# Gate and down products of a mixture-of-experts block, in two 256-column halves

### Which function is being tuned?

```python
def expert_block(args):
    tok, wb, e = args
    xb = xt_pad[tok]
    gate, up = jnp.split(xb @ w_gu[e], 2, axis=-1)      # w_gu[e]: 1024 x (512 + 512)
    yb = (jax.nn.silu(gate) * up) @ w_down[e]           # w_down[e]: 512 x 1024
    return yb.astype(f32) * wb[:, None]
```

### What was edited?

Gate is made as two passes over all eight slices of k, each for 256 of its 512 columns; in place of 24 matmuls of 512 columns there are 48 of 256. The first pass of an expert's first block waits for the weight pieces, the second for none. Down is made as two passes over its four slices of k, each for half of the columns of both banks. Sizes, buffers, semaphores and all that the other engines do stay.

```diff
-                    for k in range(KC):
-                        if first and piece_of(k, gate_c) is not None:
-                            pe.wait_ge(w_split, NP * e + piece_of(k, gate_c) + 1)
-                        last = mm3(pe, ps_g[:, :], xT_hi[:, k, :], xT_lo[:, k, :], w_hi[:, k, 0:DE],
-                                   w_lo[:, k, 0:DE], k == 0, k == KC - 1)
+                    for a in range(2):
+                        c = slice(a * HE, (a + 1) * HE)
+                        for k in range(KC):
+                            if first and a == 0 and piece_of(k, gate_c) is not None:
+                                pe.wait_ge(w_split, NP * e + piece_of(k, gate_c) + 1)
+                            last = mm3(pe, ps_g[:, c], xT_hi[:, k, :], xT_lo[:, k, :], w_hi[:, k, c],
+                                       w_lo[:, k, c], k == 0, k == KC - 1)
                     last.then_inc(gate_done, 1)
...
-                    for k in range(KD):
-                        if first:
-                            pe.wait_ge(w_split, NP * e + DP + k + 1)
-                        if k % 2 == 0:
-                            pe.wait_ge(h_lo, 2 * b + k // 2 + 1)
-                        for h in range(2):
-                            c = slice(h * 512, h * 512 + 512)
-                            last = mm3(pe, ps_y[:, c], hT_hi[:, k, :], hT_lo[:, k, :], w_hi[:, KC + k, c],
-                                       w_lo[:, KC + k, c], k == 0, k == KD - 1)
+                    for a in range(2):
+                        for k in range(KD):
+                            if first and a == 0:
+                                pe.wait_ge(w_split, NP * e + DP + k + 1)
+                            if a == 0 and k % 2 == 0:
+                                pe.wait_ge(h_lo, 2 * b + k // 2 + 1)
+                            for h in range(2):
+                                c = slice(h * 512 + a * 256, h * 512 + a * 256 + 256)
+                                last = mm3(pe, ps_y[:, c], hT_hi[:, k, :], hT_lo[:, k, :], w_hi[:, KC + k, c],
+                                           w_lo[:, KC + k, c], k == 0, k == KD - 1)
                     last.then_inc(down_done, 1)
```

### What does the profiler show before the change?

One profiled execution on the slowest core, in us unless ns is written; L12 is line 12 of the kernel. 1 busy time (PEld: TensorE's weight loads), 2 busy tenths in 40 slices (PEclk: granted clock), 3 DMA queues, 4 the chain that ended last, 5 costly groups with the idle time before them and its releaser, 6 DMA issues. The chain is left out here.

```text
span 2311.3 us, 33486 instructions
## 1 busy us (share of the span) xinstructions
PE 1954.6 (85%) x10314; PEld 1651.5 (71%) x10315; DVE 1269.0 (55%) x2064; ACT 1027.9 (44%) x1882; POOL 196.9 (9%) x203
## 2 busy tenths in 40 slices
PE   5999998689999476767999589999999999999800
PEld 4888887467777376766888468788888888888700
DVE  5232231475777355554333578856546866665677
ACT  5333332455565233333222167755545756564500
POOL 0000000100000000000000011111010111111143
PEclk9999999799999678778999689999999999999955
DMA  6344432532332678774444269977565986777587
GB/s 209 109 155 153 163 145 104 132 128 79 96 113 87 153 200 218 195 223 140 145 145 178 104 247 370 356 295 284 202 263 209 370 346 230 296 299 272 203 280 270
DMA packets 224181, 471.98 MB, mean 204 GB/s; under 512 B 30000, under 2 KB 108096, under 8 KB 224144
## 3 DMA queue, kind: packets, MB, share of 16 engines
q1 hardware_dynamic: 195744, 367.20, 46.5%
q0 software_dynamic: 17312, 63.97, 7.9%
q10 hardware_dynamic: 11088, 40.38, 4.3%
HBM read 349.14 MB, written 122.34 MB: 204 GB/s over the span
## 5 line engine op out<-in xcount | busy, mean ns | idle before, releaser
L1858 DVE TENSOR_TENSOR we_lo<-w_stage,we_hi 128x1024 fp32r<-128x1024 f32 (+1 forms) x416 | 451.0, 1137 | 47.1 <-ACT we_hi L1793 41.8
L1793 ACT ACTIVATE we_hi<-w_stage 128x1024 fp32r<-128x1024 f32 (+1 forms) x416 | 377.8, 992 | 49.4 <-DMA w_stage<-in_w_gu_dram 49.3
L65 PE MATMUL ps_u<-wt_hi,xT_hi 128*128 128x512 f32 x512 | 202.7, 396 | 9.2 <-DVE wt_lo L311 9.2
L65 PE MATMUL pe_u<-we_hi,xe_hi 128*128 128x256 f32 x720 | 203.2, 282 | 3.5 <-DVE we_lo L1858 3.5
L65 PE MATMUL pc_u<-xc_hi,wc_hi 128*128 128x512 f32 (+1 forms) x416 | 168.6, 405 | 42.2 <-DVE wc_lo L713 37.5
L67 PE MATMUL ps_u<-wt_hi,xT_lo 128*128 128x512 f32 x512 | 201.0, 393 | 0.0
L66 PE MATMUL ps_u<-wt_lo,xT_hi 128*128 128x512 f32 x512 | 200.8, 392 | 0.0
L66 PE MATMUL pe_u<-we_lo,xe_hi 128*128 128x256 f32 x720 | 199.7, 277 | 0.0
L67 PE MATMUL pe_u<-we_hi,xe_lo 128*128 128x256 f32 x720 | 199.7, 277 | 0.0
L67 PE MATMUL pc_u<-xc_hi,wc_lo 128*128 128x512 f32 (+1 forms) x416 | 165.7, 398 | 0.0
L66 PE MATMUL pc_u<-xc_lo,wc_hi 128*128 128x512 f32 (+1 forms) x416 | 165.2, 397 | 0.0
(11 more groups left out here) (289 smaller groups left out, 3824.7 us busy)
## 6 DMA issues: line engine op xcount, KB each, us to landing
w_stage<-in_w_gu_dram SPq DMA_DIRECT2D x256, 512.0 KB, 9.0
w_stage<-in_w_down_dram SPq DMA_DIRECT2D x128, 512.0 KB, 11.7
s_ys<-ysb ACTq DMA_DIRECT2D x45, 512.0 KB, 8.1
s_ys<-zero_y POOLq DMA_DIRECT2D x16, 1024.0 KB, 5.3
s_kR<-res SPq DMA_DIRECT2D x40, 256.0 KB, 2.4
r_kr<-s_kR SPq DMA_DIRECT2D x16, 640.0 KB, 11.6
x_in<-in_x_dram SPq DMA_DIRECT2D x16, 512.0 KB, 3.8
wt_stage<-in_w_in_dram SPq DMA_DIRECT2D x32, 256.0 KB, 4.4
```

The source lines that it names most:

```text
L65: pe.matmul(out, ah, bh, start=first, stop=False)
L1793: act.activation(w_hi[:, k, c], w_stage[:, k, c], ACT.Copy).then_inc(w_hid, 1)
L1858: dve.tensor_tensor(w_lo[:, k, c], w_stage[:, k, c], w_hi[:, k, c].bitcast(F32), ALU.subtract).then_inc(w_split, 1)
```

### How fast was the old version?

| what | value |
|---|---|
| median of three runs | 2313.03 us |
| span of the profiled execution | 2311.3 us |
| PE busy, whole span | 1954.6 us (85%) |
| DVE busy / ACT busy, whole span | 1269.0 us (55%) / 1027.9 us (44%) |
| 1600 to 1700 us: PE busy, DMA share, granted clock | 100.00 us, 0.67, 1.00 |
| 1400 to 1500 us: PE busy, DMA share, granted clock | 94.42 us, 0.96, 1.00 |
| weight split on DVE, L1858 | 416 operations, 1137 ns each |
| weight split on ACT, L1793 | 416 operations, 992 ns each |

### What was expected?

TensorE was taken to bound the expert phase, DMA only some runs of single-block experts. The terms 13.4 - 3.7 - 2.7 gave about 7 us net saved, so 2306 us, range 2298 to 2317.

### What happened to the run time?

The kernel now needs 0.70% more time.

The kernel got slower: 2325.1 us median of six runs (2322.06 to 2331.69) against 2311.96 us (2304.4 to 2318.07), ratio 1.0070 with a 95% interval of 1.0047 to 1.0092. The execution profiled after took 2331.69 us, span 2330.1 us. It is the longest of the six, so what is summed from its trace comes to 19 us where the medians differ by 13.

A forecast was written before the change was run, and what follows sets the result against it.

The forecast's parts named there:

- The change turns each 512-column matmul into such a pair and saves about 6.2 ns: Gate and down: 233 ns for a 512-column matmul against 227 ns for two of 256, 0.30 us saved a block.
- the term of 13.4 us: Gate and down: the gross saving, 48 x 6.2 ns = 0.30 us a block, over 45 blocks.
- what counts is the start-to-start time: TensorE's matmuls overlap, so their cost is start to start, not listed duration: 233 ns for each gate matmul of 512 columns.
- A first half that asks for all weight slices sooner: Gate: its first half asks for all eight weight slices in 2.7 us instead of 5.6.
- No gain where DMA sets the pace: Blocks paced by the next expert's weights, and the one ahead of each run, give back nothing: 12 or 13 blocks, 3.7 us.
- a lag paid at the end of such a run: After DMA-paced runs: about 0.9 us lost, hidden while DMA sets the pace, paid some three times: 2.7 us.
- The strongest way to a slower kernel: Gate's first half: VectorE's splits late by about 1 us in all 32 experts, 32 us lost against 10 gained, 2335 us.

### Why was the prediction wrong?

**The outcome.** The prediction was 2306 us, 7 us faster, and the range ended at 2317; the kernel took 2325.1 us, 0.7% more. The main cause is the down product. With down alone in halves the kernel took 2328.4 us against 2315.5 (ratio 1.0068, the whole loss); with gate alone, 2316.3 (1.0002). In blocks 9 to 44, down alone cost 10.7 us, as the whole change did, and gate alone gave back 0.5.

Down loses at two places, of about the same size in the trace. The first is the step to the next expert, which needs 2.36 us of branches and register loads; these run while issued matmuls are worked off. With wide matmuls 13 were left, worth 3.16 us; with narrow ones 17 were left, worth 2.0 us, and TensorE stood still for about 0.39 us at each change of expert, 11.0 us in 28 of them. The second is the wait for weight pieces in the middle of down, 0.42 us in a first block, about 11.8 us in 28 of them. With each slice of k finished in both halves before the next, which removes the second, the ratio fell from 1.0070 to 1.0041, and the intervals overlap. With the last six matmuls of each block wide again as well, the idle time at the step was gone too and the ratio was 0.9989. About a third of that last gain (5.6 of 16.7 us in the traces) lies in blocks 0 to 8, where one of two long branches was missing.

**"The change turns each 512-column matmul into such a pair and saves about 6.2 ns": the size was too large.** Gate of a block behind an expert's first fell from 5.60 to 5.44 us, 6.7 ns a matmul. But a product of narrow matmuls ran at one of two paces, about 113.3 or 117.8 ns from start to start, and the up product from which the saving was taken was at the fast one. At the slow one a pair costs 235.6 ns against 233.3. In the changed kernel gate of 14 of 28 first blocks (blocks 4 to 44) and down of 11 of the 13 later blocks ran at the slow pace. With the mean distances of gate and down in first and later blocks, waits left out (115.9, 113.3, 114.8 and 117.2 ns), the term of 13.4 us comes to an estimated 5.8 us.

**Reading the pace from inside a product ("what counts is the start-to-start time"): the step that failed.** It was applied to a block's end, where matmuls also hide the control code, and that place was put at nothing. The trace of before held both numbers: the branch started 3.16 us before gate and the control code took 2.36 us. The margin was 0.8 us, and halving the width took 1.1 us.

**A first half that asks for all weight slices sooner: seen for gate, missed for down.** The prediction worked out what the first half of gate meets and never did so for down, which has the same order of loops and its own weight pieces. There the last piece was ready 2.45 us into down; it had been asked for at 4.2 us and was now asked for at 2.2. From its start to the next gate, down of first blocks took 6.22 us against 5.68. With both halves of a slice made before the next slice, which asks at the old times, it took 5.80 us. In gate the effect was real and small: with gate alone in halves, the first blocks' gate took 5.97 us against 5.72.

**No gain where DMA sets the pace, and a lag paid at the end of such a run: wrong in sign.** The six blocks 3 to 8 took 115.7 us, not 121.4. The likely reason is that the delays ahead of them let the weights get ahead; between 1420 and 2170 us ScalarE's waits for weights from DMA fell from 43.1 to 22.2 us. These stretches paid back some of the loss.

**The strongest way to a slower kernel** had 1 us lost at the gate of every expert, 2335 us. The side was right, the place was not: in the changed kernel the first blocks' gate took 5.70 us against 5.72.

**What was not thought of: the code itself.** The PE instructions grew by 2160 matmuls and as many weight loads executed, and the code in memory with them: 18 instruction packets of 16 KB fetched in place of 16. The branch over the inner loop took 2.5 and 6.3 us for experts 0 and 1 in place of 0.35, the clock fell from 2.4 to 1.2 GHz after that idle time, and blocks 0 to 2 took 70.7 us instead of 56.6. The Trainium skill says in "Runtime: NRT & Kernel Launch", section "Instruction fetch mechanics", that a taken branch whose target isn't in the pages held forces a fetch before execution goes on; the trace agrees in kind, with packets of 16,384 bytes fetched in both stalls. In the kernel before, such packets came 1.3 and 3.8 us after the start of the same two branches, and neither branch was long. From the third expert on the same branch took 0.2 us. In net time this is the smaller part, but not a small one: blocks 0 to 8 took 8.4 us more and blocks 9 to 44 took 10.7 us more. The kernel with gate alone in halves had branches of 4.6 and 4.3 us and still stood at 1.0002, as the DMA-set blocks behind gave 5.6 of 9.4 us back. A kernel with halves only in the 13 later blocks had them too and took 2325.7 us against 2315.5. That they depend on the length of the jumped code alone is false: with halves only in the first blocks, where that code was as short as before, two branches took 2.3 and 3.3 us. What decides is open.

### What carries over to other kernels?

When matmuls are cut narrower, look at what follows the last of them: branches and register loads of the queue are hidden by the time, not the number, of the matmuls issued ahead. Keep the last few before such a place wide, or read in the trace of before how long ahead of the next product the branch starts. And when an order of loops is turned so that a first pass runs over all slices, recompute for every product when each piece is asked for, against when its maker is done.

### What did the runs show of the hardware?

- The number of matmuls still to run when TensorE's queue reaches a given branch is nearly constant: at the end of first blocks 13 in all 27 cases between 1430 and 2180 us of the kernel before, 17 in all 27 of the changed one, and 17 with the last six matmuls of the block wide; at the end of the inner loop, where no wait stands in down, 17 before and 16 after. Two narrow ones don't stand for one wide one there.
- The same 256-column matmul with its weight load runs at about 113.3 ns in some products and 117.8 in others, at the full granted clock: in the kernel before, up of 9 of the 41 blocks 4 to 44 ran at the slow pace; in the changed one gate and up of 14 of 28 first blocks did and of no later one, and down of 11 of 13 later ones. No experiment here tells why.
- With float32 operands split in two, 512 columns take 233.3 ns and twice 256 take 227 at best, so the narrower form is not slower by itself.
- Longer TensorE code in a loop gave one or two branches of 2.3 to 6.4 us on the first passes in each of the seven kernels with it, and none in the kernel before (one profiled execution each).
